# Low weight halves in the raw slots, two waits left out, and sample scores in pairs, in a streaming encoder step

### What does this kernel compute?

```python
p_mem_k = jnp.einsum('bmd,lde->lbme', mem_prompt, xa_wk)      # and p_mem_v with xa_wv
for l in range(2):
    if l == 0:   # z = x @ w_in: u, gate, c_q, c_kv, k_pe
        mix = concat([rg_lru(conv(u)) * gelu(gate), latent_attention(rms(c_q) @ w_uq, rms(c_kv), rope(k_pe))]) @ w_out
    else:
        mix = pool_mixer(x)                                   # four 512 x 512 products
    x = layer_norm(ALPHA * x + mix)
    q = (x @ wq).reshape(B, T, 4, 512)
    p = softmax(einsum('bqhd,bkhd->bhqk', q, k) * 512 ** -0.5)  # 256 memory tokens, 4 heads
    x = layer_norm(ALPHA * x + einsum('bhqk,bkhd->bqhd', p, v) @ wo)
    x = layer_norm(ALPHA * x + square(relu(x @ w_up)) @ w_down)  # hidden 8192
```

### What was edited?

- WL lies over RAW: the low half is written into the raw slot that it was computed from, and has four slots. A raw slot is loaded again once TensorE has used the chunk (`chunk_used`), not once it has been split.
- `linear_body` does not wait for `cq_out0` and `cq_out1`.
- Splits of the four uq chunks take the 1536 columns that are loaded, not 2048.
- In cross-attention, the sample scores of two heads are taken together after the second head's keys, their matmuls in turn; before, each head's four stood ahead of its prompt scores.
- The loop over the second half of w_out is unrolled on TensorE.

The core of the diff (left out: the same replacement of `WL[:, h, ...]` by the raw slot's index in the other products):

```diff
@@ -54,7 +54,7 @@
-                         ("WL", 16 * KB), ("AREA", 72 * KB), ("CST", C_END * 4), ("PR", 310 * 4), ("ONES", 512),
+                         ("AREA", 72 * KB), ("CST", C_END * 4), ("PR", 310 * 4), ("ONES", 512),
...
@@ -76,7 +76,7 @@
     WH = sb("WH", [P, SPLIT_SLOTS, CHUNK_ELEMS], lay["WH"], f32r)
-    WL = sb("WL", [P, SPLIT_SLOTS, CHUNK_ELEMS], lay["WL"], f32r)
+    WL = sb("WL", [P, RAW_SLOTS, CHUNK_ELEMS], lay["RAW"], f32r)
     CST = sb("CST", [P, C_END], lay["CST"])
...
@@ -249,7 +249,7 @@
             if not fresh:
-                sp.wait_ge(chunk_split, c0 + j - RAW_SLOTS + 1 + step * i)
+                sp.wait_ge(chunk_used, c0 + j - RAW_SLOTS + 1 + step * i)
             shape = src.shape
...
@@ -290,7 +290,7 @@
-            sp.wait_ge(chunk_split, c - RAW_SLOTS + 1)
+            sp.wait_ge(chunk_used, c - RAW_SLOTS + 1)
             for dst, src in zip(dsts, srcs):
...
@@ -393,13 +393,14 @@
-        def chunk_mms(h, bank, rhs, first, final):
+        def chunk_mms(c, bank, rhs, first, final):
+            h, s = c % SPLIT_SLOTS, c % RAW_SLOTS
             for k in range(8):
                 for m in range(2):
                     w = slice(k * 256 + m * P, k * 256 + m * P + P)
                     xh, xl = rhs(k)
-                    mm = product(ps[:, bank + m, 0:T], WH[:, h, w], WL[:, h, w], xh, xl,
+                    mm = product(ps[:, bank + m, 0:T], WH[:, h, w], WL[:, s, w], xh, xl,
                                  first and k == 0, final and k == 7)
...
@@ -409,7 +410,8 @@
                     pe.wait_ge(sem(f"{before[0]}{b}"), before[1])
-                pe.wait_ge(*reached(f"{name}_out{b}", i))
+                if name != "cq":
+                    pe.wait_ge(*reached(f"{name}_out{b}", i))
                 for q in range(2):
...
@@ -675,26 +677,22 @@
-        def attention_rows(i, b, first=False):
+        def attention_rows(c, first=False):
             def rhs(k):
                 if first:
                     pe.wait_ge(sem("mla_ol"), k + 3)
                 return XH[:, LT + k, :], XL[:, LT + k, :]
-            c0 = PHASES["wout"] + b
             if first:
                 pe.wait_ge(sem("mla_sm"), NU)
-            elif b == 0 or type(i) is not int:
-                pe.wait_ge(sem(f"wout_out{b}"), i)
-            pe.wait_ge(chunk_split, c0 + 1 + 2 * i)
-            chunk_mms(c0 % SPLIT_SLOTS, 4 if first else 2 * b, rhs, True, True).then_inc(chunk_used, 1)
-        attention_rows(0, 0, True)
-        attention_rows(0, 1)
-        with pe.Fori(1, 4) as i:
-            for b in range(2):
-                attention_rows(i, b)
+            elif c >= 2:
+                pe.wait_ge(sem(f"wout_out{c % 2}"), c // 2)
+            pe.wait_ge(chunk_split, PHASES["wout"] + c + 1)
+            chunk_mms(PHASES["wout"] + c, 4 if first else 2 * (c % 2), rhs, True, True).then_inc(chunk_used, 1)
+        for c in range(8):
+            attention_rows(c, c == 0)
         residual_sums("wout")
...
@@ -722,15 +720,13 @@
-                def sample():
+                if h % 2:
                     for k in range(4):
-                        last = nc.tensor.matmul(ps[32 * h:32 * h + 32, 6, 0:256], QX[:, 4 * h + k, TP:T],
-                                                kt[:, k, 256:512], start=k == 0, stop=k == 3)
-                    return last
-                sample_last = sample()
+                        for hh in (h - 1, h):
+                            last = nc.tensor.matmul(ps[32 * hh:32 * hh + 32, 6, 0:256], QX[:, 4 * hh + k, TP:T],
+                                                    KT[hh % 2][:, k, 256:512], start=k == 0, stop=k == 3)
                 if h == 3:
-                    sample_last.then_inc(sem(f"{x}_s"), 1)
+                    last.then_inc(sem(f"{x}_s"), 1)
                 for t in range(2):
...
@@ -1140,7 +1136,7 @@
                     if h >= 2 and k == 0:
-                        act.wait_ge(*reached(f"{x}_s", h - 1))
+                        act.wait_ge(*reached(f"{x}_s", 2))
                     A(KT[h % 2][:, k, :], ps[:, k % 2, :], ACT.Copy).then_inc(sem(f"{x}_kt"), 1)
...
@@ -1375,12 +1371,13 @@
             s, h = (c0 + j) % RAW_SLOTS, (c0 + j) % SPLIT_SLOTS
+            n = 4 * 384 if not step and PHASES["uq"] <= c0 + j < PHASES["uq"] + 4 else CHUNK_ELEMS
             dve.wait_ge(load_sem[s], loaded_count(c0 + j) + step * 4 * i)
             if c0 + j >= SPLIT_SLOTS or step:
                 dve.wait_ge(chunk_used, c0 + j - SPLIT_SLOTS + 1 + step * i)
-            V.tensor_copy(WH[:, h, :], RAW[:, s, :]).then_inc(split_hi, 1)
+            V.tensor_copy(WH[:, h, 0:n], RAW[:, s, 0:n]).then_inc(split_hi, 1)
             dve.wait_ge(split_hi, c0 + j + 1 + step * i)
-            V.tensor_tensor(WL[:, h, :], RAW[:, s, :], WH[:, h, :].bitcast(f32), ALU.subtract
+            V.tensor_tensor(WL[:, s, 0:n], RAW[:, s, 0:n], WH[:, h, 0:n].bitcast(f32), ALU.subtract
                             ).then_inc(chunk_split, 1)
         def sub(out, x, high):
...
```

More of the change, by code:

```diff
@@ L378, in mem_body @@
                     j = 4 * half + q
-                    h = (c0 + j) % SPLIT_SLOTS
+                    h, s = (c0 + j) % SPLIT_SLOTS, (c0 + j) % RAW_SLOTS
                     pe.wait_ge(chunk_split, c0 + j + 1 + 8 * i)
@@ L384, in mem_body @@
                             last = product_moving(ps[:, 2 * half + t, :], kk, t, WH[:, h, k * 512:k * 512 + 512],
-                                                  WL[:, h, k * 512:k * 512 + 512], kk == 0, kk == NK - 1)
+                                                  WL[:, s, k * 512:k * 512 + 512], kk == 0, kk == NK - 1)
                     last.then_inc(chunk_used, 1)
@@ L422, in rhs @@
                         return XH[:, 8 * q + k, :], XL[:, 8 * q + k, :]
-                    chunk_mms((c0 + j) % SPLIT_SLOTS, 2 * b, rhs, q == 0, q == 1).then_inc(chunk_used, 1)
+                    chunk_mms(c0 + j, 2 * b, rhs, q == 0, q == 1).then_inc(chunk_used, 1)
         def sums(tiles, start, stop):
@@ L468, in down_body @@
                     pe.wait_ge(chunk_split, c0 + j + 1 + 8 * i)
-                    chunk_mms((c0 + j) % SPLIT_SLOTS, 2 * b,
+                    chunk_mms(c0 + j, 2 * b,
                               lambda k: (HH[:, 8 * q + k, :], HL[:, 8 * q + k, :]), q == 0, q == 3
@@ L498, in _ @@
             pe.wait_ge(chunk_split, c0 + q + 1)
-            chunk_mms((c0 + q) % SPLIT_SLOTS, 0, lambda k: (XH[:, 8 * q + k, :], XL[:, 8 * q + k, :]),
+            chunk_mms(c0 + q, 0, lambda k: (XH[:, 8 * q + k, :], XL[:, 8 * q + k, :]),
                       q == 0, q == 1).then_inc(chunk_used, 1)
@@ L512, in _ @@
             w = slice(k * P, (k + 1) * P)
-            last = product(ps[:, 2, 0:T], WH[:, c0 % SPLIT_SLOTS, w], WL[:, c0 % SPLIT_SLOTS, w], XH[:, k, :],
+            last = product(ps[:, 2, 0:T], WH[:, c0 % SPLIT_SLOTS, w], WL[:, c0 % RAW_SLOTS, w], XH[:, k, :],
                            XL[:, k, :], k == 0, k == NK - 1)
@@ L530, in _ @@
         for n in range(4):
-            h = (c0 + n) % SPLIT_SLOTS
+            h, s = (c0 + n) % SPLIT_SLOTS, (c0 + n) % RAW_SLOTS
             pe.wait_ge(chunk_split, c0 + n + 1)
@@ L539, in _ @@
                     w = slice(k * 384 + m * P, k * 384 + m * P + P)
-                    last = product(ps[:, 3 * (n % 2) + m, 0:T], WH[:, h, w], WL[:, h, w], CQH[:, k, :], CQL[:, k, :],
+                    last = product(ps[:, 3 * (n % 2) + m, 0:T], WH[:, h, w], WL[:, s, w], CQH[:, k, :], CQL[:, k, :],
                                    k == 0, k == 3)
@@ L558, in _ @@
         c0 = PHASES["uk"]
-        h = c0 % SPLIT_SLOTS
+        h, s = c0 % SPLIT_SLOTS, c0 % RAW_SLOTS
         pe.wait_ge(chunk_split, c0 + 1)
@@ L566, in _ @@
                 w = slice(k * 1024 + n * P, k * 1024 + n * P + P)
-                last = product(ps[:, n % 3, 0:KEYS], WH[:, h, w], WL[:, h, w], CKH[:, k, 0:KEYS],
+                last = product(ps[:, n % 3, 0:KEYS], WH[:, h, w], WL[:, s, w], CKH[:, k, 0:KEYS],
                                CKL[:, k, 0:KEYS], k == 0, k == 1)
@@ L571, in _ @@
         c1 = PHASES["uv"]
-        h1 = c1 % SPLIT_SLOTS
+        h1, s1 = c1 % SPLIT_SLOTS, c1 % RAW_SLOTS
         pe.wait_ge(chunk_split, c1 + 1)
@@ L582, in _ @@
                 nc.tensor.matmul(ps[:, n % 3, :], kh, WH[:, h1, w], start=k == 0, stop=False)
-                nc.tensor.matmul(ps[:, n % 3, :], kh, WL[:, h1, w], start=False, stop=False)
+                nc.tensor.matmul(ps[:, n % 3, :], kh, WL[:, s1, w], start=False, stop=False)
                 last = nc.tensor.matmul(ps[:, n % 3, :], kl, WH[:, h1, w], start=False, stop=k == 1)
@@ L656, in recurrent_rows @@
                 pe.wait_ge(sem("wrec_out"), c)
-            chunk_mms((PHASES["wrec"] + c) % SPLIT_SLOTS, 2, lambda k: (XH[:, k, :], XL[:, k, :]), True, True
+            chunk_mms(PHASES["wrec"] + c, 2, lambda k: (XH[:, k, :], XL[:, k, :]), True, True
                       ).then_inc(chunk_used, 1)
@@ L839, in _ @@
```

(2 more changed lines are left out.)

### Where does the old version spend its time?

How to read it: one execution, slowest core, us unless ns; L and a number is a source line. 1 busy time by engine, 2 the same in 40 slices (tenths; PEclk the granted TensorE clock), 3 DMA queues, 4 the chain that set the end, 5 groups by cost and what they waited for, 6 DMA issues and landing times.

```text
span 3116.4 us, 47899 instructions
## 1 busy us (share of the span) xinstructions
PE 3012.7 (97%) x20530; PEld 2856.8 (92%) x20530; DVE 1915.5 (61%) x1496; ACT 413.2 (13%) x763; POOL 90.6 (3%) x64
## 2 busy tenths in 40 slices
PE   7999998799999999999999998999999999999998
PEld 6888897798989899999999996898999999999997
DVE  5666665866636755555555658744676555566565
ACT  2000003221220211000110003311031100011001
POOL 0000000101000000000000001000000000000000
PEclk9999999999999999999999999999999999999999
DMA  6666653335444455555555552443445555555552
GB/s 241 223 217 211 225 181 94 110 100 176 130 140 135 122 162 166 169 164 162 162 163 165 158 173 73 151 160 122 148 135 162 164 168 166 162 162 162 163 160 71
DMA packets 432696, 489.09 MB, mean 157 GB/s; under 512 B 16801, under 2 KB 388279, under 8 KB 431223
## 3 DMA queue, kind: packets, MB, share of 16 engines
q1 hardware_dynamic: 421344, 453.01, 46.5%
q0 software_dynamic: 4432, 18.15, 1.7%
q10 hardware_dynamic: 6836, 16.73, 1.5%
HBM read 476.47 MB, written 11.40 MB: 157 GB/s over the span
## 4 chain that ended last, share of the span: by engine, by line
PE 89%; DVE 8%; ACT 1%; issue 1%; DMA 1%; ACTq 0%; DVEq 0%
PE ps L234 24%; PE ps L236 24%; PE ps L235 24%; PE ps L392 4%; PE ps L394 4%; PE ps L393 4%; DVE WL L1383 3%; DVE X L1642 1%; PE ps L455 1%; DVE WH L1381 1%; PE ps L736 1%; PE ps L760 1%; DVE XL L1637 1%; PE ps L727 0%; DMA RAW<-in_xa_wk 0%
## 5 line engine op out<-in xcount | busy, mean ns | idle before, releaser
L234 PE MATMUL ps<-XH,WH 128*128 128x288 f32 x3760 | 1118.6, 297 | 39.9 <-issue 13.1
L236 PE MATMUL ps<-XH,WL 128*128 128x288 f32 x3760 | 1112.9, 296 | 0.0
L235 PE MATMUL ps<-XL,WH 128*128 128x288 f32 x3760 | 1112.8, 296 | 0.0
L1381 DVE CAST WH<-RAW 128x2048 fp32r<-128x2048 f32 x433 | 537.9, 1242 | 849.3 <-PE ps L236 719.2
L1383 DVE TENSOR_TENSOR WL<-RAW,WH 128x2048 fp32r<-128x2048 f32 x433 | 1018.4, 2352 | 14.9
L234 PEld LDWEIGHTS ps<-XH,WH 128*128 128x128 f32 x3760 | 709.2, 189 | 50.1 <-issue 29.7
L235 PEld LDWEIGHTS ps<-XL,WH 128*128 128x128 f32 x3760 | 709.8, 189 | 0.5
L236 PEld LDWEIGHTS ps<-XH,WL 128*128 128x128 f32 x3760 | 709.5, 189 | 0.0
L234 PE MATMUL ps<-HH,WH 128*128 128x288 f32 x2048 | 604.7, 295 | 1.7 <-DVE WL L1383 1.7
L236 PE MATMUL ps<-HH,WL 128*128 128x288 f32 x2048 | 604.3, 295 | 0.0
L235 PE MATMUL ps<-HL,WH 128*128 128x288 f32 x2048 | 603.9, 295 | 0.0
(11 more groups left out here) (255 smaller groups left out, 1488.6 us busy)
## 6 DMA issues: line engine op xcount, KB each, us to landing
RAW<-in_mlp_up SPq DMA_DIRECT2D x128, 1024.0 KB, 5.5
RAW<-in_mlp_down SPq DMA_DIRECT2D x128, 1024.0 KB, 5.3
RAW<-in_xa_wk SPq DMA_DIRECT2D x32, 1024.0 KB, 5.1
RAW<-in_xa_wv SPq DMA_DIRECT2D x32, 1024.0 KB, 5.1
RAW<-in_xa_wq SPq DMA_DIRECT2D x32, 1024.0 KB, 5.4
RAW<-in_xa_wo SPq DMA_DIRECT2D x32, 1024.0 KB, 5.3
RAW<-in_w_in SPq DMA_DIRECT2D x22, 1024.0 KB, 5.4
RAW<-in_w_out SPq DMA_DIRECT2D x16, 1024.0 KB, 5.4
```

The source lines that it names most:

```text
L234: nc.tensor.matmul(out, wh, xh, start=start, stop=False)
L235: nc.tensor.matmul(out, wh, xl, start=False, stop=False)
L236: return nc.tensor.matmul(out, wl, xh, start=False, stop=stop)
L1381: V.tensor_copy(WH[:, h, :], RAW[:, s, :]).then_inc(split_hi, 1)
```

### What were the times without the change?

| what | before |
|---|---|
| time, median of 3 runs (lowest to highest) | 3118.47 us (3118.36 to 3118.89) |
| the profiled execution's own time | 3118.16 us |
| its span | 3116.4 us |
| TensorE (PE) busy | 3012.7 us, 97% |
| VectorE (DVE) busy | 1915.5 us, 61% |
| ScalarE (ACT) busy | 413.2 us, 13% |
| granted TensorE clock, mean of the span | 0.991 |
| chain of work that ended last | PE 89%, DVE 8%, ACT 1%, issue 1%, DMA 1% |

### Faster or slower?

The kernel now needs 0.65% less time.

| what | before | after |
|---|---|---|
| time, median (lowest to highest), 4 runs each | 3118.41 us (3116.73 to 3118.89) | 3098.39 us (3093.17 to 3101.68) |
| ratio after/before, 95% interval | | 0.9935 (0.9918 to 0.9952) |
| profiled execution's own time | 3118.16 us | 3096.0 us |
| its span | 3116.4 us | 3094.2 us |
| VectorE busy | 1915.5 us | 1911.5 us |

The kernel became 20.0 us faster on the medians; the profiled executions, which the rows come from, are 22.2 us apart. TensorE is still busy 97% of the span.

What follows compares the result with a forecast made beforehand. The prediction took TensorE, busy 97% of the span, to bound the kernel. Its terms, 17 + 7 + 2 = 26 us less, gave 3092 us, range 3084 to 3103 us, with 0.92 for faster by over 0.2%.

Steps and rivals of the forecast that it cites:

- this term: Latent stage, waits before both cq blocks: idles of 4.08 and 9.05 us and lower-clock chunks go, together about 17 us.
- The second term: Cross-attention sample scores: pairing heads halves their matmul time, 3.6 us per layer, 7 us in all.
- The third term: Four uq splits narrowed to 1536 of 2048 columns: under 1 us each, about 2 us reaching the end.
- the one against it: Raw slots come free about two chunks later; loads land in 5.1 us, so no new wait was expected.
- the strongest way to a slower kernel: Memory stage: late loads stall each of 64 chunks one microsecond, costing 64 us, ending at 3156 us; slower given 0.05.

### Why was the prediction right, and where its sum leaned too far?

The main cause of the 20 us is the pair of waits left out in front of the cq blocks. With only these two waits put back into the changed kernel it took 3115.22 us where it takes 3098.39 us, and TensorE's idles of 4.08 us and 9.0 us returned. From the staging copy at the end of the first memory chunks to the sum of squares behind the latent stage, the chain of waits takes 472.30 us before (76.43 to 548.73) and 454.61 us after (74.55 to 529.16): 17.7 us. The steps, before and after:

```profile
76.43 1.03 ACT STG L918
...
548.73 1.95 PE ps L506 x8
```

```profile
74.55 1.03 ACT STG L914
...
529.16 1.95 PE ps L508 x8
```

Over the profiled executions of all the kernels that were run, this stretch takes 472.2 to 473.3 us with the two waits and 454.6 to 454.7 us without them, with the old slots as with the new. Of the 17.7 us, 13.1 us were idle. The rest fits work at the lower clock behind the idles: the kernel before was granted 0.86 of full speed from 488 to 500 us and 0.81 from 520 to 536 us, the changed kernel 1.00 in both windows, and 0.14 of 12 us and 0.19 of 16 us make 4.7 us. The prediction said about 17 us for this term. Its reason held too: the waits named a count on a semaphore shared by several signals, so a wait for a bank that had long been free stood behind exponentials that TensorE did not need.

The second term, sample scores of two heads in turn, was put at 7 us, a little low by its own rows, since half of 7.5 us per layer is nearer 3.8 than 3.6 us. From the first key copy to the last weighted sum of each cross-attention the start-to-start time fell from 50.35 to 46.48 us in the first layer (890.01 to 940.36, now 869.52 to 916.00) and from 50.36 to 46.48 us in the second, 7.8 us in all. Eight matmuls of two heads take 1.92 us, four of one head took 1.89 us. The order matters: the same eight in the same place, one head after the other, took 2.81 us. A pair of runs that differ in the pairing alone bears the term out: with the new slots and both cq waits in place, the kernel took 3125.53 us with the old sample scores and 3115.22 us with the paired ones, 10.3 us between the medians, of which the two stretches show 7.8 us. The Trainium skill, "TensorEngine Tiling (Array Packing)", section Key Properties, says that tiles of the array, here 32 columns wide, operate independently and can run matmuls in parallel. The trace agrees, at 1.92 us for two heads in turn; one after the other they ran in parallel only in part.

The third term, about 2 us from the narrower uq splits, fits: from the sum of squares to the rotary products it is 45.83 us before and 43.97 us after, 1.9 us. No run has these splits as its only difference; the two kernels with whole splits took 45.83 and 45.85 us here, those with narrow ones 43.45 to 45.15 us, so the gain lies between 0.7 and 2.4 us.

The step that failed is the one against it: raw slots would come free about two chunks later, "so I expect no new wait". In the steady stages it held; the memory stage, where the prediction saw the strongest way to a slower kernel in loads that land late, shows no new wait, and TensorE was busy 329.79 of 330 us there before and after. It failed at one edge. The last use of the MLP's weights now releases a 1 MB load in the same moment in which the pooling state's 120 KB are asked for. These land in 6.2 us where they took 3.6 us, TensorE stands 2.7 us, and the clock-keeping matmuls behind the idle (products that nobody reads, put there to keep TensorE busy) take 4.47 us where they took 2.77 us: 2.7 + 1.7 = 4.4 us given back. Holding that one load until the state had landed won the 4.4 us back in this stretch; the median fell by 3.6 us, 3095.57 us beside 3099.16 us, which alone would not be clear of the noise. The Trainium skill, "DMA: Bandwidth & Descriptors", section Issuing engines are not separate DMA queues, says that transfers issued by different engines run on the same 16 DMA engines and interleave. The trace agrees, with 6.2 us beside the 1 MB load and 2.8 us without it.

So the new slots, with the narrower splits and the unrolled loop, gained nothing by themselves: with these alone the kernel took 3125.53 us beside 3119.15 us for the kernel before, ratio 1.0013 (1.0003 to 1.0023), and with the two waits left out and the pairs, but the old slots, it took 3093.94 us, below the 3098.39 us of the whole change. The 4.4 us at the pooling state are shown as a cause; less some 2 us from the narrower splits they leave about 2.5 us, which lies inside that interval (1 to 7 us). The rest of the 6.4 us between the medians is not separated from the granted clock, which differs from run to run.

The terms as measured, 17.7 + 7.8 + 1.9 - 4.4 = 23.0 us, stand beside 22.2 us between the profiled executions and 20.0 us between the medians. That they come so near is in part luck, for elsewhere the two executions differ with the granted clock: the changed kernel won 1.9 us before the first of these stretches (clock 1.00 against 0.98) and 1.6 us behind the rotary products (1.00 against 0.94), and lost 2.5 us in the latent attention (0.89 to 0.97 against 1.00) and 1.7 us in the last weighted sum of the second layer (5.38 us where it took 3.69 us; 0.72 from 2112 to 2118 us against 1.00). The prediction's sum of 26 us left out the 4.4 us; the range held because it was wide enough for them.

### What carries over to other kernels?

When several signals share one semaphore, a wait for "none so far" of a late signal is a wait for all the signals counted before it: read each wait as the count that it really asks for. When a buffer is released later, look not only at the steady loop but at the edges, where the new moment of release can coincide with a small transfer that somebody is waiting for. Narrow matmuls of different column groups should be issued in turn, not one group after another: here eight took 1.92 us in turn and 2.81 us in series.

### What did the runs show of the hardware that was not expected?

The time of one and the same kernel goes with its granted clock. The kernel before took 3116.5 to 3126.74 us in 19 runs on one chip, with a mean granted clock of 0.987 to 0.992; the slowest run had 0.987, the fastest 0.991. In the latent attention, whose instructions the change leaves alone but for the place of WL and, towards the end, the unrolled loop, three consecutive windows of the changed kernel, and behind them the same work in the kernel before, show it:

```profile
599.30:614.30 15.00, 13.85 (x106) 12.45 (x105) 5.87 (x15) 5.18 (x16) 0.00 (x0) 0.89 0.26 85
614.30:629.30 15.00, 15.00 (x95) 13.96 (x95) 10.29 (x14) 2.29 (x8) 0.00 (x0) 0.97 0.43 140
629.30:644.30 15.00, 15.00 (x98) 14.42 (x97) 8.47 (x16) 2.83 (x9) 0.00 (x0) 0.92 0.21 72
...
622.40:637.40 15.00, 12.55 (x105) 11.40 (x106) 5.84 (x16) 5.22 (x16) 0.00 (x0) 1.00 0.31 96
637.40:652.40 15.00, 15.00 (x97) 14.01 (x98) 10.28 (x14) 2.25 (x7) 0.00 (x0) 1.00 0.23 71
652.40:667.40 15.00, 15.00 (x108) 14.69 (x107) 8.38 (x16) 3.17 (x10) 0.00 (x0) 1.00 0.41 129
```

The third from last column is the granted clock, the mean over a window of its two levels, 1.2 and 2.4 GHz: 0.89, 0.97 and 0.92 of full speed, where the profiled execution of the kernel before has 1.00, although TensorE is busy throughout in the second and third. From there to the first layer norm this execution takes 150.07 us (599.35 to 749.42) and that of the kernel before 147.52 us (622.40 to 769.92). Neither the slots nor the loop decide it: with both as before, the cq waits left out and the pairs, the stretch took 149.95 us; with both changed and the cq waits back it took 147.43 us. All five executions without the cq waits took 149.95 to 151.60 us, those with them 147.52, 147.43 and 151.45 us, so whether the missing waits have a part in it stays open. The last two come from kernels that differ in the sample scores alone, which run later: with the same instructions up to there, two single executions can differ by 4 us in one stretch, here at a mean granted clock of 0.99 and 0.95.
